# Norm of the last tile ahead of centring, two-deep q, k rows, and the conv norm's variance, root and inverse inside the attention

## The chip, the cores and the metric

The kernel runs on one core of a Trainium2 chip. Its engines are TensorE (PE; its weight loads are shown as PEld), VectorE (DVE), ScalarE (ACT), GpSimd (POOL) and SyncE (SP, which here only issues transfers). They run side by side, each through its own list of instructions, and meet at semaphores. The metric is the device time of the whole program in microseconds. Layers, tiles, heads and sums are counted from 0 in what follows, except that "layer 1" and "layer 2" are the two layers in order.

## The reference, cut to what matters

Two layers of a decoder over 512 prompt rows and 8 sampled rows (one new token for each of 8 sequences with 512 cached positions). All is float32. In each layer:

```python
q, k, v, a, gt = split(rmsnorm(x) @ w_in)          # 512 columns each
q, k = rope(rmsnorm_per_64(q)), rope(rmsnorm_per_64(k))
u = a * sigmoid(gt)
y = depthwise_conv_31(u) + b                       # over time, 512 channels
xc = y - mean(y)                                   # "centring"
cnv = silu(xc * rsqrt(mean(xc * xc) + eps) * g + b)
p = softmax(q k^T / 8), causal                     # 8 sub-heads
att = rmsnorm((p[even] - lam * p[odd]) @ v)        # 4 heads
x = x + concat(att, cnv) @ w_out
x = x + hier_moe(rmsnorm(x))                       # 16 experts, 2 per row
```

The sampled rows use the cached keys and values, which are fetched page by page; k, v and the last rows of u are outputs too.

## The kernel before, in words

Nothing is planned by a tool: the order of work on each engine is the order in which it is written, and every dependency is a semaphore. One loop runs over the two layers; inside, rows go in tiles of 128 (four prompt tiles) and a small tile with the 8 sampled rows, which is done first. So i = 0 is the sampled tile, and i = 1 to 4 are prompt tiles 0 to 3.

The part that the change touches lies between the gated input of the convolution and the output projection of each layer.

- DVE does the convolution (31 taps, two channel groups at a time, L1478) and between its pieces `rows_norm(i)`: it reads q and k of tile i from two PSUM banks, divides by the root, multiplies by the norm's weights (`head_rows`; "head multiplies" below), applies the rotation, and leaves the rows in `qk_rows`. TensorE turns them (`turn_qk`), ACT stores the keys to memory and copies the turned rows (`keys_out`).
- `qk_rows` is one deep: `rows_norm(i)` waits until the key store of tile i-1 has landed (`k_out`) and, from i = 2, until TensorE has turned it. It lies in the first half of `probs`; ACT's squares (`qk_sq`) and the scratch of the rotation (`rope`) share the other half, so ACT waits for the rotation of the tile before (`qsq_read`).
- For the sampled rows, the scores against the cached keys are made beside this: TensorE spreads the query of sequence b over all partitions, ACT copies it (`replicate(b)`), POOL multiplies four pages by it (L1317), DVE sums the products (`score_sums(b)`, L1539). The products have two places, so POOL waits for the sums of b-2. `replicate(b)` has two places too, and waits for POOL's product b-2.
- The norm of the convolution: TensorE sums over channels (`means`), DVE subtracts (`centre`, L1521), ACT squares (`squares_of_conv`), TensorE sums again (`variances`), ACT takes the root, DVE inverts it (L1530) and multiplies (`normalise`). All of that stands ahead of the attention. `variances` uses banks 2 and 3, which scores 1 need.
- The attention has 16 steps n, one per tile and head: `scores` on TensorE, `softmax_a` on DVE (causal mask, maximum, a scaling of the two maxima at L1605), `exps` on ACT, `softmax_b` on DVE (the weights of the two sub-heads are combined, L1618; "weighting" below), `turn_att` on TensorE, `weights_out` on ACT, `values` on TensorE. DVE does softmax_a two steps ahead. The sampled rows' own attention is inserted at fixed n, and from n = 8 its cached values are fetched and multiplied, one sequence per step. ACT's copy `weights_out(0)` reuses the memory of `replicate`, and so waits for POOL's last product. After the last values x is fetched again and the experts' weights begin to load.

L1382 is the helper for all two-tensor operations of DVE, L599 that for all turns on TensorE, L1059 that for the roots on ACT.

Of the kernel before, what the change touches and what calls it, by code (L numbers as in the profile page):

```python
# [46 lines left out]
CH = 4  # L47
# [16 lines left out]
MAX_SPILL = 8  # L64
SPILL_J = 4
# [128 lines left out]
def hybrid_step(nc, a, o, x_rows, xn_rows):  # L194
# [17 lines left out]
    with ExitStack() as ctx:  # L212
# [30 lines left out]
        qk_rows = probs[:, 0:2, :]  # L243
        qk_sq = probs[:, 2:4, :]
# [42 lines left out]
        rope = qk_sq[:, 0, :].rearrange("p (s n) -> p s n", s=4)  # L287
# [79 lines left out]
        qsq_read = sem("qsq_read")  # L367
        qk_free = sem("qk_free")
        qk_ok = sem("qk_ok")
        k_out = sem("k_out")  # L370
# [110 lines left out]
        def _(sp):  # L481
# [21 lines left out]
            with sp.Fori(0, DEPTH) as l:  # L503
# [45 lines left out]
                sp.dma_start(x[0:DEC, 4, :], x_rows[SEQ:TOK, :]).then_inc(x_again, 16)  # L549
                weights = (w_gate, w_up, w_down)  # L550
# [41 lines left out]
            sp.wait_ge(k_out, DEPTH * 80)  # L592
# [3 lines left out]
        def _(pe):  # L596
# [10 lines left out]
            with pe.Fori(0, DEPTH) as l:  # L607
# [74 lines left out]
                def turn_qk(i):  # L682

                    pe.wait_ge(qk_ok, l * TILES + i + 1)
                    if i >= 2:
                        pe.wait_ge(qkt_ok, l * SAMPLE + i - 1)
                    for j in range(2):
                        for h in range(HEADS):
                            mm = turn(bank[5 + j][:, h * P:(h + 1) * P], qk_rows[:, j, h * P:(h + 1) * P], P)
                    mm.then_inc(qkt_ps, 1)  # L690
# [34 lines left out]
                def variances():  # L725
                    pe.wait_ge(csq_ok, l + 1)
                    for c in range(CH):
                        pe.matmul(bank[2][:, :], ones, sq_conv[:, c, :], start=(c == 0), stop=(c == CH - 1))
                    for c in range(CH):
                        mm = pe.matmul(bank[3][:, 0:DEC], ones, u_smp[:, c, :], start=(c == 0), stop=(c == CH - 1))  # L730
# [12 lines left out]
                variances()  # L743
# [4 lines left out]
                def scores(n):  # L748
                    qt, h = items[n]
                    if n == 1:  # L750
                        pe.wait_ge(std_ok, l + 1)
                    if n == 0:
                        pe.wait_ge(qkt_ok, l * SAMPLE + SAMPLE)
                        pe.wait_ge(qk_free, l * TILES + TILES)
                    if n >= 2:
                        pe.wait_ge(exp_ok, l * 16 + n - 1)
                    width = (qt + 1) * P
                    for j in range(2):
                        mm = pe.matmul(bank[2 * (n % 2) + j][:, 0:width], qk_t[64 * j:64 * j + 64, 0, h, cols(qt)],  # L759
                                       qk_t[64 * j:64 * j + 64, 1, h, 0:width], start=True, stop=True)  # L760
                    mm.then_inc(s_ps, 1)
# [32 lines left out]
                def sampled_scores():  # L794

                    pe.wait_ge(dec_in, l + 1)
                    pe.sem_inc(pe_tick, 1)
# [29 lines left out]
                pe.wait_ge(rep_ok, l * DEC + DEC)  # L827
                scores(0)
                scores(1)
                for n in range(16):  # L830
# [225 lines left out]
        def _(act):  # L1056
# [5 lines left out]
            with act.Fori(0, DEPTH) as l:  # L1062
# [55 lines left out]
                def squares(i):  # L1118
# [4 lines left out]
                    if i >= 1:  # L1123
                        act.wait_ge(qsq_read, l * TILES + i)
                    else:
                        act.wait_ge(st_ps, l + 1)
# [5 lines left out]
                    act.drain()  # L1132
                    root(rs[0:n, 0:16], ss[0:n, 0:16], 1.0 / HD, n).then_inc(qsq_ok, 1)
# [4 lines left out]
                def keys_out(i):  # L1138
# [4 lines left out]
                    act.dma_start(dst.rearrange("a p n -> (a p) n"), qk_rows[0:n, 1, :]).then_inc(k_out, 16)  # L1143
# [37 lines left out]
                act.activation(rs_conv[:, 0:SEQ], bank[2][:, :], ACT.Sqrt, bias=cs("eps"), scale=1.0 / AW)  # L1181
                act.activation(rs_conv[:, SEQ:TOK], bank[3][:, 0:DEC], ACT.Sqrt, bias=cs("eps"), scale=1.0 / AW)\
                    .then_inc(std_ok, 1)
                replicate(7)
                keys_out(TILES - 1)

                def exps(n):
# [3 lines left out]
                    if n == 0:  # L1191
                        act.wait_ge(k_out, l * 80 + 80)
# [38 lines left out]
                act.wait_ge(cn_ok, l + 1)  # L1231
# [148 lines left out]
        def _(v):  # L1380
# [26 lines left out]
            with v.Fori(0, DEPTH) as l:  # L1407
# [74 lines left out]
                def rows_norm(i):  # L1482
# [6 lines left out]
                    if i >= 1:  # L1489
                        v.wait_ge(k_out, l * 80 + 16 * i)  # L1490
                    if i >= 2:
                        v.wait_ge(qkt_ps, l * SAMPLE + i - 1)
                    for j in range(2):
                        last = tt(qk_rows[0:n, j, :].rearrange("p (h d) -> p h d", d=HD),
# [4 lines left out]
                    for j in range(2):  # L1499
                        q4 = qk_rows[0:n, j, :].rearrange("p (h d) -> p h d", d=HD)  # L1500
                        tt(q4, q4, head_rows[0:n, j:j + 1, :].to_broadcast([n, SUBS, HD]), ALU.mult)
                    v.drain()
                    both = qk_rows[0:n, :, :].rearrange("p s (h d) -> p (s h) d", d=HD)
# [12 lines left out]
                    v.engine_nop().then_inc(qsq_read, 1)  # L1516
# [10 lines left out]
                def normalise():  # L1527
# [4 lines left out]
                    tt(conv[:, :, :], conv[:, :, :], rs_conv.unsqueeze(1).to_broadcast([P, CH, TOK]), ALU.mult)\  # L1532
                        .then_inc(cn_ok, 1)
# [31 lines left out]
                v.tensor_copy(q_smp, qk_rows[0:DEC, 0, :]).then_inc(q_smp_ok, 1)  # L1565

                tt(qk_new, qk_rows[0:DEC, 0, :], qk_rows[0:DEC, 1, :], ALU.mult)
# [102 lines left out]
                softmax_a(1)  # L1670
                for n in range(16):
# [337 lines left out]
```

## Time and profile before

| | us |
|---|---|
| median of 3 runs | 1558.29 (1557.93 to 1560.68) |
| the profiled execution | 1560.4 |
| its span | 1558.6 |
| TensorE busy | 1289.2 (83%) |
| VectorE busy | 646.5 (41%) |
| ScalarE busy | 234.5 (15%) |
| GpSimd busy | 151.7 (10%) |

The span is the time from the first to the last instruction that the profile shows; the time of an execution has a little more around it. Busy shares are means over the whole program. TensorE's is high because of the experts, which take more than half of the span, while from the convolution to the middle of the attention of each layer VectorE is the busier engine. In a timeline each row is a run of like instructions in order of time: start, busy time or extent in us, engine, line, operation, what it writes and reads, how many, and in square brackets how long the engine was idle before and what released it.

### The profile page before, as it was taken

How to read it: one execution, taken by the hardware profiler on the slowest of the kernel's cores; microseconds unless marked ns; L12 is line 12 of the kernel's file. 1: busy time of each engine (PE TensorE's matmuls, PEld its weight loads, DVE VectorE, ACT ScalarE, POOL GpSimd, SP SyncE). 2: the span in 40 equal slices, each digit the busy share in tenths (PEclk: the TensorE clock that was granted, in tenths of full speed). 3: DMA queues.
4: the chain of work that ended last, by engine and by line, in shares of the span. 5: the costliest groups of instructions: out<-in, count | busy, mean ns of one | idle time of the engine just before them, and what ended most of it. 6: DMA issues, size and time to landing. Idle time of an engine off the chain costs nothing.

```text
span 1558.6 us, 15148 instructions
## 1 busy us (share of the span) xinstructions
PE 1289.2 (83%) x4582; PEld 613.2 (39%) x4582; DVE 646.5 (41%) x1404; ACT 234.5 (15%) x736; POOL 151.7 (10%) x80
## 2 busy tenths in 40 slices
PE   1999983789739998999739999648995599999994
PEld 1553441334424443444325544323443244434441
DVE  2479988642362111111035799887324321111110
ACT  2002232321100000000020113233301000000000
POOL 0001322000000110110100022400000001111001
PEclk9999995699859999999969999857997699999997
DMA  7700233166343999899475013323832459999983
GB/s 254 289 1 29 68 122 121 56 230 255 110 182 122 320 384 384 328 386 363 91 253 221 0 58 98 96 89 108 299 161 83 187 202 359 381 336 391 386 293 89
DMA packets 102113, 318.96 MB, mean 205 GB/s; under 512 B 10488, under 2 KB 11058, under 8 KB 101932
## 3 DMA queue, kind: packets, MB, share of 16 engines
q1 hardware_dynamic: 84066, 275.49, 47.4%
q0 software_dynamic: 8048, 26.35, 7.1%
q10 hardware_dynamic: 9914, 16.09, 3.0%
q8 instruction: 40, 0.66, 0.2%
q14 instruction: 45, 0.37, 0.1%
HBM read 294.88 MB, written 33.87 MB: 211 GB/s over the span
## 4 chain that ended last, share of the span: by engine, by line
PE 52%; DVE 19%; DMA 12%; DVEq 8%; issue 5%; ACT 1%; ACTq 1%; SPq 1%; POOL 0%; POOLq 0%
PE bank L968 19%; PE bank L992 9%; PE bank L640 8%; PE bank L884 7%; DMA w_last<-in_w_up 5%; PE bank L599 4%; DVE conv L1478 4%; DVEq L1480 3%; DVE probs L1382 2%; DVE sc_dec L1539 2%; DMA x_rows<-qk_t,rows_g 2%; DVE conv L1462 1%; DVE conv L1382 1%; DVE u_t L1382 1%; DMA x<-in_w_up 1%
## 5 line engine op out<-in xcount | busy, mean ns | idle before, releaser
L968 PE MATMUL bank<-ring,probs 128*128 128x512 f32 (+1 forms) x736 | 308.0, 612 | 11.7 <-DMA w_last<-in_w_up 7.6
L671 PE MATMUL bank<-ring,feat 128*128 128x512 f32 (+1 forms) x480 | 182.0, 594 | 1.6 <-ACT v_rows L1122 1.6
L968 PEld LDWEIGHTS bank<-ring,probs 128*128 128x128 f32 (+1 forms) x736 | 119.2, 178 | 160.4 <-issue 152.1
L1382 DVE TENSOR_TENSOR probs<-bank,vec_g 128x512 f32<-128x512 f32 x52 | 33.7, 686 | 353.7 <-PE bank L599 353.7
L640 PE MATMUL bank<-feat,ring 128*128 128x512 f32 x256 | 140.1, 641 | 2.2 <-DVE feat L1382 2.2
L992 PE MATMUL bank<-ring,v_rows 128*128 128x512 f32 (+1 forms) x320 | 126.9, 593 | 1.5 <-ACT v_rows L1267 1.5
L671 PEld LDWEIGHTS bank<-ring,feat 128*128 128x128 f32 (+1 forms) x480 | 74.9, 170 | 102.3 <-issue 102.2
L1317 POOL TENSOR_TENSOR w_last<-x 128x2048 f32<-128x2048 f32 x16 | 73.5, 4610 | 399.8 <-ACT x L1157 293.0
L1478 DVE SCALAR_TENSOR_TENSOR conv<-u_t,conv_w,conv 128x512 f32<-128x512 f32 x120 | 105.4, 919 | 5.2 <-issue 0.9
L1904 DVE TENSOR_SCALAR qk_t<-bank,gate 128x512 f32<-128x512 f32 x26 | 19.5, 751 | 196.9 <-PE bank L997 196.9
L1342 POOL DMA_INDIRECT x_rows<-qk_t,rows_g x32 | 49.6, 1551 | 515.3 <-DVE qk_t L1904 468.9
L1462 DVE SCALAR_TENSOR_TENSOR conv<-u_t,conv_w,conv 128x512 f32<-128x512 f32 x120 | 90.2, 751 | 17.3 <-issue 13.2
L599 PE MATMUL bank<-const,qk_t 128*128 128x128 f32 (+1 forms) x210 | 33.9, 306 | 71.7 <-DMA probs<-in_conv_w 56.0
L968 PE MATMUL bank<-w_last,probs 128*64 128x512 f32 (+1 forms) x160 | 84.5, 610 | 0.4 <-DMA x<-in_w_up 0.4
L992 PEld LDWEIGHTS bank<-ring,v_rows 128*128 128x128 f32 (+1 forms) x320 | 52.0, 180 | 63.8 <-issue 63.6
L641 PEld LDWEIGHTS bank<-feat,ring 128*128 128x128 f32 x256 | 49.0, 192 | 62.0 <-issue 62.0
L1331 POOL DMA_INDIRECT qk_t<-xn_rows,rows_g x26 | 27.0, 1040 | 476.1 <-DVEq L1884 425.6
L884 PE MATMUL bank<-w_last,feat 128*128 128x512 f32 (+1 forms) x160 | 68.2, 616 | 0.0
L884 PE MATMUL bank<-ring,feat 128*128 128x512 f32 (+1 forms) x160 | 64.2, 597 | 0.0
L599 PE MATMUL bank<-const,probs 128*128 128x128 f32 (+1 forms) x152 | 31.1, 330 | 38.8 <-DVE probs L1618 38.7
L759 PE MATMUL bank<-qk_t 64*128 64x128 f32 (+3 forms) x128 | 37.4, 680 | 26.2 <-ACT probs L1196 23.7
L599 PEld LDWEIGHTS bank<-const,qk_t 128*128 128x128 f32 (+1 forms) x210 | 28.4, 210 | 72.7 <-issue 71.8
(246 smaller groups left out, 1427.2 us busy)
## 6 DMA issues: line engine op xcount, KB each, us to landing
ring<-in_w_gate SPq DMA_DIRECT2D x24, 2048.0 KB, 21.1
ring<-in_w_up SPq DMA_DIRECT2D x22, 2048.0 KB, 20.8
ring<-in_w_down SPq DMA_DIRECT2D x20, 2048.0 KB, 12.2
ring<-in_w_in SPq DMA_DIRECT2D x10, 2048.0 KB, 17.8
x<-in_cache_k SPq DMA_DIRECT2D x64, 256.0 KB, 3.1
x<-in_cache_v SPq DMA_DIRECT2D x64, 256.0 KB, 2.9
feat<-in_w_down SPq DMA_DIRECT2D x8, 2048.0 KB, 20.7
w_last<-in_w_gate SPq DMA_DIRECT2D x6, 2048.0 KB, 16.0
```

The costliest lines, as they stand in the source:

```text
L599: return pe.transpose(dst, src, ident[0:rows, 0:rows])
L640: pe.matmul(main[:, :], w, feat[:, k, 0:SEQ], start=(k == 0), stop=(k == KC - 1))
L641: mm = pe.matmul(smp, w, feat[:, k, SEQ:TOK], start=(k == 0), stop=(k == KC - 1))
L671: mm = pe.matmul(dst[j][rows_at(t, j), :], feat[:, k, cols(t)], ring[:, 2 + j, k * AW:(k + 1) * AW], start=(k == 0), stop=(k == KC - 1))
L884: mm = pe.matmul(bank[2 * (t % 2) + j][rows_at(t, j), :], feat[:, k, cols(t)], w[:, (k % 4) * D + j * AW:(k % 4) * D + (j + 1) * AW], star ...
L968: mm = pe.matmul(bank[2 + 2 * b + j][rows, :], xe_t[:, b, k, rows], slots[s][:, k * F:(k + 1) * F], start=(k == 0), stop=(k == KC - 1))
L992: mm = pe.matmul(bank[j][rows, :], hid_t[:, b, k, rows], slots[s][:, k * D + j * F:k * D + (j + 1) * F], start=(k == 0), stop=(k == FC - 1))
L1317: pool.tensor_tensor(qk_prod[:, half, :, :], pages[:, half * 4:half * 4 + 4, :], q_rep[:, half:half + 1, :].to_broadcast([P, PAGES, AW]), ...
L1342: pool.indirect_dma_start(out=x_rows[:, :], out_offset=bass.IndirectOffsetOnAxis(ap=rows_g[0:n, at:at + 1], axis=0), in_=ye[0:n, b, :], in ...
L1382: return v.tensor_tensor(out, in0, in1, op)
L1462: v.scalar_tensor_tensor(acc, u_t[:, c, bass.ds(w, SEQ)], conv_w[:, c, bass.ds(w, 1)], acc, ALU.mult, ALU.add)
L1478: v.scalar_tensor_tensor(conv[:, k, 0:SEQ], u_t[:, k, bass.ds(w, SEQ)], conv_w[:, k, bass.ds(w, 1)], conv[:, k, 0:SEQ], ALU.mult, ALU.add)
```

## The change

It does five things. (1) `qk_rows` gets two places and moves from `probs` to slot 1 of the weight ring, which is empty at that time; `qk_sq` and `rope` move there too, each with its own place. The key store has a semaphore for each place, and the waits for it move: `rows_norm(i)` waits for the store and the turn of tile i-2, ACT no longer waits before its squares or its first exponentials, and SP waits for the stores before it loads the experts' weights. (2) The norm of the last tile comes before the centring, and TensorE turns tile 3 in its list ahead of the means. (3) `variances` moves from ahead of the attention to step 1 of it, in banks 5 and 7, and the root to step 3 on ACT; a dummy exponential is put ahead of the last `keys_out`. (4) The inverse comes at step 9, and the multiplication in two halves at steps 10 and 13. (5) `score_sums(5)` comes behind the second softmax_a.

```diff
-        qk_rows = probs[:, 0:2, :]
-        qk_sq = probs[:, 2:4, :]
+        qk_rows = ring[:, 1, 0:4 * AW].rearrange("p (b s n) -> p b s n", b=2, s=2)
+        qk_sq = ring[:, 1, 4 * AW:6 * AW].rearrange("p (s n) -> p s n", s=2)
-        rope = qk_sq[:, 0, :].rearrange("p (s n) -> p s n", s=4)
+        rope = ring[:, 1, 6 * AW:7 * AW].rearrange("p (s n) -> p s n", s=4)
...
# SP, after the second reload of x, and at the end of the program
+                for b in range(2):
+                    sp.wait_ge(k_out[b], 16 * K_OUTS[b] * l + 16 * K_OUTS[b])
...
# TensorE
                 def variances():
                     pe.wait_ge(csq_ok, l + 1)
+                    pe.wait_ge(rep_ok, l * DEC + DEC)
                     for c in range(CH):
-                        pe.matmul(bank[2][:, :], ones, sq_conv[:, c, :], ...)
+                        pe.matmul(bank[5][:, :], ones, sq_conv[:, c, :], ...)
...
-                    if i == TILES - 1:
-                        means()
                     spread(2 * i - 2)
                     turn_qk(i - 1)
-                variances()
+                means()
                 spread(7)
                 turn_qk(TILES - 1)
                     if n == 1:
-                        pe.wait_ge(std_ok, l + 1)
+                        pe.wait_ge(xc_ok, l + 1)
...
                     if n >= 1:
                         values(n - 1)
+                    if n == 1:
+                        variances()
...
# ACT
-                    if i >= 1:
-                        act.wait_ge(qsq_read, l * TILES + i)
                     ... squares of the tile ...
+                    if i >= 1:
+                        act.wait_ge(qk_free, l * TILES + i)
...
-                    if i == TILES - 1:
-                        squares_of_conv()
                     replicate(2 * i - 2)
                     keys_out(i - 1)
-                act.wait_ge(var_ps, l + 1)
-                ... the two roots ...
+                act.activation(small[:, 20:21], cs("eps"), ACT.Exp)
+                keys_out(TILES - 1)
+                squares_of_conv()
                 replicate(7)
-                keys_out(TILES - 1)
...
+                    if n == 3:
+                        root_of_conv()
# DVE
-                    if i >= 1:
-                        v.wait_ge(k_out, l * 80 + 16 * i)
                     if i >= 2:
-                        v.wait_ge(qkt_ps, l * SAMPLE + i - 1)
+                        v.wait_ge(k_out[i % 2], 16 * K_OUTS[i % 2] * l + 16 * (i // 2))
+                    if i >= 3:
+                        v.wait_ge(qkt_ps, l * SAMPLE + i - 2)
...
                 score_sums(3)
+                rows_norm(4)
                 centre()
-                rows_norm(4)
                 score_sums(4)
-                score_sums(5)
-                normalise()
...
                 softmax_a(0)
                 softmax_a(1)
+                score_sums(5)
...
+                    if n == 9:
+                        inverse_of_conv()
+                    if n == 10 or n == 13:
+                        normalise(0 if n == 10 else 2)
```

## Rows read from the trace of the kernel before

**Rows 1.** The page: the chain that ended last, shares of the span by line.

```profile
PE bank L968 19%; PE bank L992 9%; PE bank L640 8%; PE bank L884 7%; DMA w_last<-in_w_up 5%; PE bank L599 4%; DVE conv L1478 4%; DVEq L1480 3%; DVE probs L1382 2%; DVE sc_dec L1539 2%; DMA x_rows<-qk_t,rows_g 2%; DVE conv L1462 1%; DVE conv L1382 1%; DVE u_t L1382 1%; DMA x<-in_w_up 1%
```

**Rows 2.** Busy time by stretch: length, PE, PEld, DVE, ACT, POOL, clock, DMA, GB/s.

```profile
220.00:244.00 24.00, 9.79 (x42) 5.51 (x41) 20.86 (x25) 6.29 (x13) 16.43 (x4) 0.75 0.53 161
244.00:300.00 56.00, 30.58 (x110) 16.57 (x110) 41.98 (x157) 16.82 (x57) 0.00 (x0) 0.53 0.18 63
300.00:338.00 38.00, 32.68 (x164) 15.73 (x165) 21.05 (x66) 13.58 (x31) 0.00 (x0) 0.86 0.56 160
```

**Rows 3.** Timeline of DVE, layer 1, last sums to softmax 4.

```profile
220.62 2.28 DVE L1521 SCALAR_TENSOR_TENSOR conv<-bank,conv 128x2048 f32<-128x2048 f32 x1
...
225.76 1.29 DVE L1382 TENSOR_TENSOR probs<-bank,rs 128x512 f32<-128x512 f32 x2 [2.60 <-DMA out_k_prompt<-probs]
...
230.39 4.84 DVE L1539 TENSOR_REDUCE sc_dec<-w_last 128x8 f32<-128x512 f32 x8 [0.23 <-issue]
235.15 3.39 DVE L1530 RECIPROCAL ring<-ring 128x520 f32<-128x520 f32 x1
238.61 5.53 DVE L1382 TENSOR_TENSOR conv<-conv,ring 128x2080 f32<-128x2080 f32 x1
244.07 0.48 DVE L1382 TENSOR_TENSOR bank<-bank,const 128x128 f32<-128x128 f32 x2
...
248.25 0.35 DVE L1618 SCALAR_TENSOR_TENSOR probs<-probs,tmp 128x128 f32<-128x128 f32 x1
...
252.89 0.50 DVE L1382 TENSOR_TENSOR bank<-bank,const 128x128 f32<-128x128 f32 x2
```

**Rows 4.** Timeline of POOL, layer 1, its multiplications.

```profile
147.87 4.83 POOL L1317 TENSOR_TENSOR w_last<-x 128x2048 f32<-128x2048 f32 x1 [145.31 <-ACT x L1157]
...
187.18 9.44 POOL L1317 TENSOR_TENSOR w_last<-x 128x2048 f32<-128x2048 f32 x2 [25.99 <-DVE sc_dec L1539]
...
218.48 8.99 POOL L1317 TENSOR_TENSOR w_last<-x 128x2048 f32<-128x2048 f32 x2 [21.86 <-DVE sc_dec L1539]
233.00 8.96 POOL L1317 TENSOR_TENSOR w_last<-x 128x2048 f32<-128x2048 f32 x2 [5.53 <-DVE sc_dec L1539]
```

**Rows 5.** The chain in order of time: start, us, what; convolution steps beside POOL.

```profile
148.41 4.84 DVE conv L1478
...
189.57 2.68 DVE conv L1478
```

**Rows 6.** Groups of DVE instructions by shape: count, busy us, mean ns, idle before.

```profile
L1904 DVE TENSOR_SCALAR qk_t<-bank,gate 128x512 f32<-128x512 f32 x26 | 19.5, 751 | 196.9 <-PE bank L997 196.9
...
L1421 DVE TENSOR_SCALAR x<-x,rs 128x1024 f32<-128x1024 f32 x8 | 5.5, 747 | 0.2
```

**Rows 7.** Timeline of PE: means, variances (layer 1, then 2), scores 4.

```profile
214.36 3.70 PE L720 MATMUL bank<-conv,const 128*128 128x512 f32 x8
...
225.40 5.29 PE L728 MATMUL bank<-u_t,const 128*128 128x512 f32 x8 [4.47 <-ACT u_smp L1170]
230.52 0.95 PE L730 MATMUL bank<-u_smp,const 128*128 128x8 f32 x8
...
251.62 1.23 PE L759 MATMUL bank<-qk_t 64*128 64x256 f32 x4
...
995.74 5.82 PE L728 MATMUL bank<-u_t,const 128*128 128x512 f32 x8 [4.47 <-ACT u_smp L1170]
```

**Rows 8.** Timeline of ACT: table before the first exponential, copy of turned weights 0.

```profile
245.46 1.28 ACT L1196 ACT_TABLE_LOAD   x1 [10.79 <-DVE mx L1605]
...
249.17 0.28 ACT L1209 ACTIVATE x<-bank 128x128 f32<-128x128 f32 x1 [0.91 <-PE bank L599]
```

**Rows 9.** Timeline of DVE: softmax 12 and 14 of layer 1, 12 of layer 2.

```profile
305.03 0.50 DVE L1382 TENSOR_TENSOR bank<-bank,const 128x128 f32<-128x128 f32 x2 [2.21 <-PE bank L759]
...
313.70 0.50 DVE L1382 TENSOR_TENSOR bank<-bank,const 128x128 f32<-128x128 f32 x2 [1.62 <-PE bank L759]
...
1075.24 0.50 DVE L1382 TENSOR_TENSOR bank<-bank,const 128x128 f32<-128x128 f32 x2 [3.23 <-PE bank L759]
```

More of the change, by code:

```diff
@@ L64 @@
 MAX_SPILL = 8
+K_OUTS = ((TILES + 1) // 2, TILES // 2)
 SPILL_J = 4
@@ L591, in _ @@
             sp.wait_ge(v_out, DEPTH * 80)
-            sp.wait_ge(k_out, DEPTH * 80)
+            for b in range(2):
+                sp.wait_ge(k_out[b], DEPTH * 16 * K_OUTS[b])
         @block.tensor
@@ L688, in turn_qk @@
                         for h in range(HEADS):
-                            mm = turn(bank[5 + j][:, h * P:(h + 1) * P], qk_rows[:, j, h * P:(h + 1) * P], P)
+                            mm = turn(bank[5 + j][:, h * P:(h + 1) * P], qk_rows[:, i % 2, j, h * P:(h + 1) * P], P)
                     mm.then_inc(qkt_ps, 1)
@@ L726, in variances @@
                     pe.wait_ge(csq_ok, l + 1)
+                    pe.wait_ge(rep_ok, l * DEC + DEC)
                     for c in range(CH):
-                        pe.matmul(bank[2][:, :], ones, sq_conv[:, c, :], start=(c == 0), stop=(c == CH - 1))
+                        pe.matmul(bank[5][:, :], ones, sq_conv[:, c, :], start=(c == 0), stop=(c == CH - 1))
                     for c in range(CH):
-                        mm = pe.matmul(bank[3][:, 0:DEC], ones, u_smp[:, c, :], start=(c == 0), stop=(c == CH - 1))
+                        mm = pe.matmul(bank[7][:, 0:DEC], ones, u_smp[:, c, :], start=(c == 0), stop=(c == CH - 1))
                     mm.then_inc(var_ps, 1)
@@ L796, in sampled_scores @@
                     pe.wait_ge(dec_in, l + 1)
+                    pe.wait_ge(std_ok, l + 1)
                     pe.sem_inc(pe_tick, 1)
@@ L825, in sampled_values @@
                     mm.then_inc(v_used, 1)
-                pe.wait_ge(rep_ok, l * DEC + DEC)
                 scores(0)
@@ L1179, in _, with root_of_conv @@
                         replicate(2 * i - 1)
-                act.wait_ge(var_ps, l + 1)
-                act.activation(rs_conv[:, 0:SEQ], bank[2][:, :], ACT.Sqrt, bias=cs("eps"), scale=1.0 / AW)
-                act.activation(rs_conv[:, SEQ:TOK], bank[3][:, 0:DEC], ACT.Sqrt, bias=cs("eps"), scale=1.0 / AW)\
-                    .then_inc(std_ok, 1)
+                act.activation(small[:, 20:21], cs("eps"), ACT.Exp)
+                keys_out(TILES - 1)
+                squares_of_conv()
                 replicate(7)
-                keys_out(TILES - 1)
+                def root_of_conv():
+                    act.wait_ge(var_ps, l + 1)
+                    act.activation(rs_conv[:, 0:SEQ], bank[5][:, :], ACT.Sqrt, bias=cs("eps"), scale=1.0 / AW)
+                    act.activation(rs_conv[:, SEQ:TOK], bank[7][:, 0:DEC], ACT.Sqrt, bias=cs("eps"), scale=1.0 / AW)\
+                        .then_inc(std_ok, 1)
                 def exps(n):
@@ L1229, in _ @@
                 act.wait_ge(dec_o, l + 1)
-                act.wait_ge(cn_ok, l + 1)
+                act.wait_ge(cn_ok, l * 2 + 2)
                 for c in range(CH):
@@ L1488, in rows_norm @@
                     v.drain()
-                    if i >= 1:
-                        v.wait_ge(k_out, l * 80 + 16 * i)
                     if i >= 2:
-                        v.wait_ge(qkt_ps, l * SAMPLE + i - 1)
+                        v.wait_ge(k_out[i % 2], 16 * K_OUTS[i % 2] * l + 16 * (i // 2))
+                    if i >= 3:
+                        v.wait_ge(qkt_ps, l * SAMPLE + i - 2)
                     for j in range(2):
-                        last = tt(qk_rows[0:n, j, :].rearrange("p (h d) -> p h d", d=HD),
+                        last = tt(qk_rows[0:n, i % 2, j, :].rearrange("p (h d) -> p h d", d=HD),
                                   bank[2 * (i % 2) + j][rows_at(t, j), :].rearrange("p (h d) -> p h d", d=HD),
@@ L1531, in normalise @@
                     v.drain()
-                    tt(conv[:, :, :], conv[:, :, :], rs_conv.unsqueeze(1).to_broadcast([P, CH, TOK]), ALU.mult)\
-                        .then_inc(cn_ok, 1)
+                def normalise(two):
+                    part = conv[:, two:two + 2, :]
+                    tt(part, part, rs_conv.unsqueeze(1).to_broadcast([P, 2, TOK]), ALU.mult).then_inc(cn_ok, 1)
                 def score_sums(b):
@@ L1564, in _ @@
                 rows_norm(0)
-                v.tensor_copy(q_smp, qk_rows[0:DEC, 0, :]).then_inc(q_smp_ok, 1)
-                tt(qk_new, qk_rows[0:DEC, 0, :], qk_rows[0:DEC, 1, :], ALU.mult)
+                v.tensor_copy(q_smp, qk_rows[0:DEC, 0, 0, :]).then_inc(q_smp_ok, 1)
+                tt(qk_new, qk_rows[0:DEC, 0, 0, :], qk_rows[0:DEC, 0, 1, :], ALU.mult)
                 v.drain()
```

17 lines of the change are left out of this document (6 added, 11 removed).

## The prediction

> **What bounds the kernel now.** I read the page first, for the share of the whole: the two lines of the experts' matmuls alone are 28% of the chain that ended last, and the change does not touch them [rows 1]. What it does touch lies between the end of the convolution and the softmax of each layer, so the next view was a table of stretches [rows 2]. There VectorE (DVE) works 20.9 of 24.0 us while TensorE works 9.8, and in the first part of the attention DVE works 42.0 of 56.0 us at a granted clock of 0.53. Only in the last part is TensorE the busier one, 32.7 us against 21.1. DVE's own timeline [rows 3] then shows the chain link by link: last sums of the scores, centring, norm of the last tile, two more sums, inverse, normalisation (5.53 us), first softmax. One wait stands in it, 2.60 us for the store of the keys of the tile before. Times below are those of layer 1 in the profiled execution; layer 2 repeats them within 0.1 us up to the softmax.
>
> **How GpSimd (POOL) and DVE meet.** This decides the sum, so I read it with care. POOL's multiplication takes 4.5 us and starts whenever a pair of score sums is read [rows 4]. [...] POOL runs 147.87 to 152.70, and a convolution step (0.75 us when nothing is in its way) started at 148.41 takes 4.84: end of POOL plus 0.55. Another at 189.57 took 2.68: it got in between the two operations of a POOL pair that began at 187.18, and that pair took 9.44 us, not 8.99 [rows 4, 5]. The normalisation at 238.61 is this too: centring, as large, takes 2.28 us, and 5.53 is what is left of POOL (to 241.96) plus its own 2.2. Operations with one SBUF tensor go on: centring (one input in PSUM), score sums and the reciprocal in the same stretch keep their time [rows 3].
>
> [...]
>
> **The change, part by part** (layer 1).
>
> 1. Rows two deep, store waits moved. The 2.60 us wait goes [rows 3]. What is late next: DVE reaches the norm of the last tile at 220.6, and its head multiplies at about 222.4 (0.5 us for the inverse of the roots and 1.3 for the two multiplies out of PSUM). POOL is then in its first operation (to 222.98). The first multiply ends 222.98 + 0.55 = 223.5, POOL's pair is stretched to 218.48 + 9.44 = 227.9, the second multiply ends at 228.5, and the rotation (1.7 us) at 230.2. Before, it was 230.3. So the removed wait gives 0.1 us.
> 2. Order. Centring (2.3 + gap) and sums 4 (2.4) follow: softmax 0 starts at 235.1, against 244.07. The gain is sums 5 (2.4), inverse (3.4) and normalisation (5.5), no longer ahead, less centring (2.4), which now is: 8.9, with item 1 9.0.
> 3. First softmax. Sums 4 release POOL's seventh product, 235.2 to 239.7, while softmax 0 runs. Its additions and reductions touch PSUM. Its last step, a tensor-by-scalar of 2 elements from SBUF to SBUF, is of a kind no row shows beside POOL. [...] Bounds: 0, and the rest of POOL, 239.7 - 236.3 = 3.4. I take 3.4. Then softmax 0 ends at 239.8, softmax 1 at 241.1, sums 5 at 243.5.
> 4. Sums 5 release POOL's last product: 243.6 to 248.2. The weighting of head 0 combines two SBUF tensors at about 244.2, and stands until 248.2 + 0.3 = 248.5. Before it ended at 248.60 [rows 3]. The copy of the turned weights on ACT needs the same product and comes no later. All 9.0 us are spent: 3.4, 2.4 for sums 5, and 4.0 of lock, less 1.0 that DVE waited there for the first exponential, whose table (1.28) is now loaded while ACT is idle [rows 8]. Net -0.1.
> 5. Variances on TensorE, behind the values of head 0. Before they took 225.40 to 231.47 in layer 1 and, with the same small ones of 0.95 behind, 6.6 us in layer 2 [rows 7], mean 6.3, partly at the lower clock; then they stood beside DVE work, now nothing covers them. DVE has two steps in hand (softmax 3, weighting 2), 250.65 to 252.84, and TensorE's own turn, values and scores filled exactly these 2.2 us [rows 3, 7]. Scores 4 stand behind the variances, and softmax 4 waits for them: +6.3. [...]
> 6. Root on ACT at step 3: two short activations, about 1 us, and two table loads of 1.28 [rows 8]. ACT works 16.8 of 56 us in that stretch [rows 2], the root stands before the weighting of head 4, and the second load falls under DVE's finishing of rows (about 6 us). Zero; without that cover 3.5.
> 7. Inverse 3.4 and two halves of the normalisation (1.2 each, POOL idle by then) at steps 9, 10, 13. At steps 9 and 10 4.7 us are added; before softmax 12 and 14 DVE sits idle 2.21 + 1.62 in layer 1, and before softmax 12 3.23 in layer 2 [rows 9]. The half at step 13 falls where TensorE is the busier engine [rows 2]. Left: about +1.0. Bounds: 0 and 5.9.
> 8. Covered: TensorE turns tile 3 before the means (4.5 us), which still end at 221.5, 8.7 us before centring. On ACT replicate 6 waits for POOL (222.98), then a copy and a table load, all before 230; squares of the convolution end at 235, 16 us before the variances. SP waits for the key stores a hundred microseconds after they landed. Loads of the cached values move with the product they wait for, and steps 8 on are 40 us away.
>
> Per layer -0.1 + 6.3 + 1.0 = 7.2, two layers 14.4. Behind the attention everything (reload of x, experts' weights) waits for its last values, so nothing takes it back. The profiled execution took 1560.4 us, span 1558.6; the median of the three runs is 1558.29. A difference of 14.4 on the median: 1572.7, I say 1572.5.
>
> [...]
>
> **Rivals.**
> - *The small step is not held* (27 in 100). Then item 3 costs 0, softmax 0 ends 236.4, sums 5 240.1, POOL's last product 244.7, weighting 244.9: -3.7 in place of -0.1. Per layer 3.6, in all +7.2: 1565.5. [...]
> - *Faster: the lock does not bite in the new order* (10 in 100), since the head multiplies get the port between POOL's operations. The norm ends at 225.3, centring 227.8, sums 4 230.3, softmax 0 starts 13.8 early. The last product then ends near 240.4 (two operations from about 231.4, when I expect its fetched keys), the copy of the turned weights follows it 8.8 earlier than at 249.17 [rows 8], variances from 241.8 to 248.1, scores 4 done 3.5 early, +1.0 later: -2.5 per layer, 1553.3. It decides if the norm of the last tile takes under 7 us. Against it: the locked steps of the trace of before [rows 5]; none went on beside a POOL operation.
> - *Worse* (9 in 100): variances all at 1.2 GHz (+2.9) or nothing of item 7 absorbed (+4.9): 1578 to 1582.
> - *Nothing else moves* (4 in 100): DVE's idle in the attention takes more than I see, 1558.
>
> **How the numbers follow.** The first case has 50 in 100, own range 1569 to 1577 (clock of the variances). The range 1556 to 1578 leaves out the faster case and most of the worse: some 18 in 100. A repetition can tell 0.2%, 3 us, from no change. Faster by that: the faster case and a little, 0.12. Same: 0.08. Slower 0.80.
>
> **What would show it.** DVE's timeline: no wait for the key store, but a head multiply of the last tile of about 4.5 us; first softmax near 235; its two-element step at 3.4 us or at 0.17 (first case or first rival); DVE idle of about 6 us before softmax 4, released by TensorE; normalisation halves at 1.2 us. I am wrong if the weighting of head 0 ends well before 245, if variances run in under 4.6 us or beside DVE work, or if the idle before softmax 12 and 14 stays as it is.

## The result, and the profile after

The changed kernel takes 1568.8 us (median of 7 runs, 1562.99 to 1570.47), the kernel before 1559.09 in 7 runs beside it. The ratio is 1.0060, 95% interval 1.0045 to 1.0076: slower by 9.7 us. Forecast was 1572.5, in 1556 to 1578. The profiled execution took 1569.81 us, span 1567.9, 9.4 more than before. TensorE is busy 82% (83% before), VectorE 42% (41%).

The table of stretches after, same columns and stretches as [rows 2]:

```profile
220.00:244.00 24.00, 7.49 (x34) 4.72 (x32) 22.64 (x36) 8.74 (x22) 12.72 (x4) 0.64 0.47 145
244.00:300.00 56.00, 31.16 (x113) 17.92 (x117) 39.38 (x127) 17.47 (x52) 4.04 (x1) 0.59 0.19 65
300.00:338.00 38.00, 29.57 (x160) 14.38 (x153) 29.77 (x84) 12.16 (x29) 0.00 (x0) 0.80 0.51 159
```

POOL now works 4.04 us behind 244, where it had none, and DVE has 8.7 us more to do in the last stretch, 5.9 of it the inverse and the halves. DVE's timeline, layer 1, answers [rows 3]:

```profile
220.95 1.29 DVE L1388 TENSOR_TENSOR ring<-bank,rs 128x512 f32<-128x512 f32 x2 [0.21 <-issue]
222.33 5.99 DVE L1388 TENSOR_TENSOR ring<-ring,head_rows 128x512 f32<-128x512 f32 x2
...
229.99 2.29 DVE L1526 SCALAR_TENSOR_TENSOR conv<-bank,conv 128x2048 f32<-128x2048 f32 x1
...
234.67 0.49 DVE L1388 TENSOR_TENSOR bank<-bank,const 128x128 f32<-128x128 f32 x2
...
235.79 3.63 DVE L1611 TENSOR_SCALAR mx<-mx 128x2 f32<-128x2 f32 x1
...
240.45 0.17 DVE L1611 TENSOR_SCALAR mx<-mx 128x2 f32<-128x2 f32 x1
240.94 2.46 DVE L1547 TENSOR_REDUCE sc_dec<-w_last 128x8 f32<-128x512 f32 x4 [0.32 <-issue]
...
243.62 0.26 DVE L1621 TENSOR_SCALAR tmp<-tmp,zs,small 128x1 f32<-128x1 f32 x1
243.97 4.22 DVE L1624 SCALAR_TENSOR_TENSOR probs<-probs,tmp 128x128 f32<-128x128 f32 x1
...
257.51 0.50 DVE L1388 TENSOR_TENSOR bank<-bank,const 128x128 f32<-128x128 f32 x2 [5.09 <-PE bank L762]
...
306.16 3.39 DVE L1535 RECIPROCAL ring<-ring 128x520 f32<-128x520 f32 x1
310.82 0.49 DVE L1388 TENSOR_TENSOR bank<-bank,const 128x128 f32<-128x128 f32 x2
312.82 1.23 DVE L1388 TENSOR_TENSOR conv<-conv,ring 128x1040 f32<-128x1040 f32 x1
```

and POOL's, which answers [rows 4]:

```profile
218.35 9.42 POOL L1323 TENSOR_TENSOR w_last<-x 128x2048 f32<-128x2048 f32 x2 [21.82 <-DVE sc_dec L1547]
234.90 4.50 POOL L1323 TENSOR_TENSOR w_last<-x 128x2048 f32<-128x2048 f32 x1 [7.12 <-DVE sc_dec L1547]
243.55 4.49 POOL L1323 TENSOR_TENSOR w_last<-x 128x2048 f32<-128x2048 f32 x1 [4.16 <-DVE sc_dec L1547]
```

Read the two together. The step at 235.79 writes two elements and takes 3.63 us; it ends 0.02 us after POOL's operation (234.90 + 4.50 = 239.40). Such a standstill of DVE until POOL's product ends is called the lock below. The same step 4.7 us later, with POOL idle, takes 0.17. The weighting at 243.97 ends 0.15 us after POOL's last product. So softmax 0 starts 9.4 us earlier than before, and the weighting of head 0 ends at 248.19 against 248.60: all of it is gone. Then 5.09 us of idle for the scores behind the variances, which is the loss. TensorE's timeline there, layer 1 and 2, answers [rows 7]:

```profile
251.07 4.98 PE L733 MATMUL bank<-u_t,const 128*128 128x512 f32 x8
255.88 0.95 PE L735 MATMUL bank<-u_smp,const 128*128 128x8 f32 x8
256.76 0.70 PE L762 MATMUL bank<-qk_t 64*128 64x256 f32 x4
...
1022.61 4.91 PE L733 MATMUL bank<-u_t,const 128*128 128x512 f32 x8
```

I measured each stretch between two marks that exist in both kernels (layer 1, layer 2, us against before): sums 2 to softmax 0 -9.27, -9.29; softmax 0 to the end of weighting 0 +8.99, +8.97; from there to softmax 4 +5.03, +4.97; softmax 4 to the output projection -0.40, +2.44. Sum +11.4. The profiled difference is 9.4. The rest lies in stages whose work is the same in both: from the output projection of layer 1 to the first convolution step of layer 2 the changed kernel takes 3.0 us less (491.3 against 494.3), and behind the output projection of layer 2 1.1 us more. The twelve traces of this document spread over 491.1 to 496.7 us in the first of these stretches, so that is no gain of the change.

### The profile page after: what moved, and what is told of

Same layout as the page of the kernel before. It is cut to its first block, busy times and chain, and to the rows that moved or that the text cites. A ratio compares the mean times of both kernels' runs of the same rounds, so it can differ in the third digit from the quotient of the medians.

```text
span 1567.9 us, 15144 instructions
## 1 busy us (share of the span) xinstructions
PE 1287.4 (82%) x4582; PEld 613.3 (39%) x4582; DVE 664.6 (42%) x1406; ACT 240.1 (15%) x742; POOL 152.5 (10%) x80
## 4 chain that ended last, share of the span: by engine, by line
PE 53%; DVE 19%; DMA 11%; DVEq 9%; issue 4%; ACT 1%; ACTq 1%; SPq 0%; POOL 0%; POOLq 0%
PE bank L973 19%; PE bank L997 9%; PE bank L644 8%; PE bank L889 7%; DMA w_last<-in_w_up 5%; PE bank L603 4%; DVE conv L1484 4%; DVEq L1486 3%; DVE ring L1388 2%; DVE sc_dec L1547 2%; DMA x_rows<-qk_t,rows_g 2%; DVE conv L1388 1%; DVEq L1607 1%; DVE u_t L1388 1%; DMA x<-in_w_up 1%
## 5 line engine op out<-in xcount | busy, mean ns | idle before, releaser
L675 PE MATMUL bank<-ring,feat 128*128 128x512 f32 (+1 forms) x480 | 185.2, 616 | 1.6 <-ACT v_rows L1127 1.6
L603 PE MATMUL bank<-const,probs 128*128 128x128 f32 (+1 forms) x88 | 22.1, 363 | 60.4 <-DVE probs L1624 60.4
L889 PE MATMUL bank<-ring,feat 128*128 128x512 f32 (+1 forms) x160 | 64.2, 597 | 0.0
L997 PE MATMUL bank<-feat,v_rows 128*128 128x512 f32 (+1 forms) x128 | 56.5, 594 | 0.0
## 6 DMA issues: line engine op xcount, KB each, us to landing
ring<-in_w_down SPq DMA_DIRECT2D x20, 2048.0 KB, 11.8
```

Of the source, the lines that this page charges most:

```text
L603: return pe.transpose(dst, src, ident[0:rows, 0:rows])
L675: mm = pe.matmul(dst[j][rows_at(t, j), :], feat[:, k, cols(t)], ring[:, 2 + j, k * AW:(k + 1) * AW], start=(k == 0), stop=(k == KC - 1))
L889: mm = pe.matmul(bank[2 * (t % 2) + j][rows_at(t, j), :], feat[:, k, cols(t)], w[:, (k % 4) * D + j * AW:(k % 4) * D + (j + 1) * AW], star ...
L997: mm = pe.matmul(bank[j][rows, :], hid_t[:, b, k, rows], slots[s][:, k * D + j * F:k * D + (j + 1) * F], start=(k == 0), stop=(k == FC - 1))
```

## The experiments

Ratios are to the kernel before, run on the same chip, with their 95% intervals. "A scaling step" is the L1611 step above.

**One element at a time, softmax 0.** Is the small step held because it has two elements?

```diff
-  v.tensor_scalar(mx[:, n % 2, 0:2], mx[:, n % 2, 2:4], -SCALE, None, ALU.mult)
+  # n == 0: columns 0 and 1 in two instructions of one element each
```

> The changed kernel, with the scaling of the two maxima in softmax 0 written as two steps of one element each instead of one step of two. Theory (the two-element step reads in two streams and is held by GpSimd's product, the one-element steps beside GpSimd in the changed kernel kept 0.15 to 0.26 us): softmax 0 ends near 236.0 instead of 239.4, sums 5 release GpSimd's last product 3.4 us earlier, weighting 0 ends near 244.7 instead of 248.1; 3.4 us less per layer, 6.8 in all, so 2 to 3 us over the kernel before instead of 9.5. Rival (the step only waited for something else that ends then, or the lock takes any SBUF step): the first scaling step takes 3.5 us as before and the time stays 9 us over. A second rival: the step gets through but DVE's next two-input step is held longer by as much: same time, weighting held 7 us.

1566.76 us, 1.0043 (1.0028 to 1.0057). No trace shows the two streams of this theory; what the traces show is how long the steps take. DVE's timeline of this kernel:

```profile
236.49 0.15 DVE L1612 TENSOR_SCALAR mx<-mx 128x1 f32<-128x1 f32 x1
236.56 0.14 DVE L1613 TENSOR_SCALAR mx<-mx 128x1 f32<-128x1 f32 x1
...
238.15 1.97 DVE L1615 TENSOR_SCALAR mx<-mx 128x2 f32<-128x2 f32 x1 [0.46 <-issue]
```

POOL runs 235.59 to 240.09 here. One element passes beside it in 0.15 us. But softmax 1's two elements now arrive while POOL still works, and stand until 240.1. A lock taken away in one place was waiting in the next: 1.6 us per layer instead of 3.4 at the end of the weighting. At softmax 4 only 1.1 and 1.2 are left, because the variances took longer here than in the changed kernel (5.51 and 5.34 us against 4.98 and 4.91):

```profile
250.15 5.51 PE L733 MATMUL bank<-u_t,const 128*128 128x512 f32 x8
```

The interval overlaps that of the changed kernel, so what this edit gains is read from the trace and not from the times.

**Variances in two parts.**

```diff
-  if n == 1: variances()
+  if n == 2 or n == 3: variances(n - 2)    # channel groups 0, 1, then 2, 3
-  if n == 3: root_of_conv()
+  if n == 4: root_of_conv()
```

> The changed kernel, with the variances in two parts behind the values of steps 2 and 3 (two channel groups each, the sampled columns in the second) and the root at step 4. Theory (in step 1 TensorE keeps DVE waiting 5.1 us for scores 4, since DVE has only 2.2 us of work in hand there; in steps 2 and 3 it has score sums to do, about 5 us each): the idle of 5.1 us before softmax 4 falls to under 0.7, per layer 4 to 5 us less, 8 to 10 in all, so within 2 us of the kernel before. Rival (the attention is held by a chain that does not run through these scores, so a wait removed is found again before softmax 5 or 6): time stays 7 to 10 us over the kernel before, with new idle of 3 us or more before softmax 5 and 6.

1557.29 us, 0.9990 (0.9976 to 1.0005). DVE and TensorE of this kernel:

```profile
250.34 0.35 DVE L1626 SCALAR_TENSOR_TENSOR probs<-probs,tmp 128x128 f32<-128x128 f32 x1
250.74 0.50 DVE L1390 TENSOR_TENSOR bank<-bank,const 128x128 f32<-128x128 f32 x2
```

```profile
251.44 2.17 PE L733 MATMUL bank<-u_t,const 128*128 128x512 f32 x4
253.54 0.70 PE L764 MATMUL bank<-qk_t 64*128 64x256 f32 x4
255.67 0.33 PE L603 MATMUL bank<-const,probs 128*128 128x128 f32 x1 [1.43 <-DVE probs L1626]
```

The wait ahead of softmax 4 is gone in both layers and none takes its place: behind the first half TensorE again waits for DVE (1.43). That is the loss of the change in one edit: 11.5 us between medians, 10.9 between ratios, and 5.0 us per layer at softmax 4.

**Centring first again**, the rest as changed.

```diff
+  centre()
   rows_norm(4)
-  centre()
   score_sums(4)
```

> The changed kernel, with centring ahead of the norm of the last tile again and the means ahead of the turn of tile 3 on TensorE, as before the change. Theory (the norm's head multiplies are held by GpSimd until 227.9 in either order, so the place behind them is dearer than the place ahead): the norm ends at 230.2 to 230.6 as now, centring is done in the held time, softmax 0 starts 2.0 to 2.4 us earlier and so does GpSimd's product that the sums release; 4 to 5 us less in all, 5 us over the kernel before. Rival (the order of the two makes no difference, what is ahead is added behind): 9 to 10 us over, norm ends at 232.5.

1565.13 us, 1.0037 (1.0021 to 1.0054). The head multiplies now start 2.3 us later, take 3.86 in place of 5.99, and the norm ends at 230.0 as in the changed kernel. POOL's seventh product starts 2.06 earlier, so softmax 0's scaling step takes 2.15 in place of 3.63. The two orders reach the end of the norm by different waits. Softmax 0 itself comes only 0.6 us earlier, and not the 2.0 to 2.4 of the forecast, since DVE waits 1.41 us for the scores:

```profile
224.63 3.86 DVE L1389 TENSOR_TENSOR ring<-ring,head_rows 128x512 f32<-128x512 f32 x2
...
234.10 0.50 DVE L1389 TENSOR_TENSOR bank<-bank,const 128x128 f32<-128x128 f32 x2 [1.41 <-PE bank L763]
...
235.24 2.15 DVE L1612 TENSOR_SCALAR mx<-mx 128x2 f32<-128x2 f32 x1
```

At the end of the weighting 2.0 us per layer are won, since POOL starts sooner. At softmax 4 1.0 and 1.3 of them are left, because the variances took 5.98 and 5.68 us here:

```profile
249.04 5.98 PE L733 MATMUL bank<-u_t,const 128*128 128x512 f32 x8
```

The medians differ by 3.7 us, with intervals that overlap; the forecast was 4 to 5.

**Rows two deep alone.** Before, with only the new place of the rows and its waits (the multiplication of the conv norm is written as two halves, in its old place).

> The kernel before with the two-deep rows in the ring slot and the moved waits for the key stores alone: order of work as before, variances, root, inverse and normalisation ahead of the attention. Theory (the 2.60 us wait for the store stood inside the time that GpSimd holds the head multiplies anyway): within 1 us of the kernel before, the two head multiplies together 4 us instead of 1.5. Rival (the wait was on the path): 5 us faster.

1554.41 us, 0.9968 (0.9955 to 0.9982). Where the store wait of 2.60 us stood, a held multiply stands, 2.5 us longer than its 1.3; softmax 0 comes no earlier (+0.06, +0.05):

```profile
221.46 1.29 DVE L1382 TENSOR_TENSOR ring<-bank,rs 128x512 f32<-128x512 f32 x2 [0.22 <-issue]
222.84 3.87 DVE L1382 TENSOR_TENSOR ring<-ring,head_rows 128x512 f32<-128x512 f32 x2
```

Two smaller gains stand elsewhere. ACT's first exponential no longer waits for the key stores, and its table is loaded in idle time, before its data are there (compare [rows 8], where the load came behind the wait):

```profile
233.44 1.28 ACT L1196 ACT_TABLE_LOAD   x1
243.91 0.37 ACT L1196 ACTIVATE probs<-bank,mx 128x128 f32<-128x128 f32 x1 [9.20 <-DVE mx L1609]
```

That gives 0.7 us per layer. And the norm of prompt tile 1 lost a wait too: from its start to the sums behind it 4.84 us, not 5.30. Together 2.4 us in two layers. The ratio says 5 us (2.8 to 7.0 by its interval), so the forecast of the whole, within 1 us of before, was wrong, though its theory about the 2.60 us wait holds. What the rest is stays open.

**Inverse and multiplication late, alone.** Before, with steps 9, 10 and 13 of the change.

> The kernel before with one part of the change: the inverse of the conv norm's roots goes to step 9 of the attention and the multiplication, in two halves, to steps 10 and 13. The variances and the root stay ahead of the attention, sums 4 and 5 stay ahead of the first softmax. Theory: softmax 0 starts 8.9 us earlier, near 235.2, and runs into POOL's last two products (233.0 to 242.0 in the trace of before). Its scaling step of two elements is held until the first of them ends (near 237.5), the same step of softmax 1 until the second ends (near 242), and the weighting of head 0 ends near 243.1 against 248.6: 5.5 us earlier. The inverse and the halves later in the attention cost 1.0 us. So 4.5 us less per layer, 9 us less in all, about 0.994 of before. Rival: inverse and halves cost their whole 5.9 us in the attention, and nothing is won: the same time as before.

1548.57 us, 0.9930 (0.9917 to 0.9944). The weighting of head 0 comes 5.5 and 5.7 us earlier, all later steps together cost 0.7 per layer. POOL runs 231.40 to 240.37 here, and softmax 1's scaling step stands to its end:

```profile
235.55 0.39 DVE L1607 TENSOR_SCALAR mx<-mx 128x2 f32<-128x2 f32 x1
...
236.98 3.42 DVE L1607 TENSOR_SCALAR mx<-mx 128x2 f32<-128x2 f32 x1
```

So this part of the change is worth some 10 us (8.7 to 12.9 by the interval) if sums 4 and 5 keep their place and the variances stay out of the attention.

**Inverse and multiplication left out of the changed kernel.**

> The changed kernel without the inverse of the conv norm's roots and without the multiplication by it (that work is left out; the conv branch goes on unnormalised). It measures what the inverse (3.4 us) and the two halves (1.2 us each) cost inside the attention. Theory: 1.0 us per layer, the rest lies beside other work: 2 us less than the changed kernel in all, some 7.5 us over the kernel before. Rival: all 5.9 us stand on the path: 12 us less than the changed kernel, 2 us under the kernel before. In the trace: DVE's idle before softmax 12 and 14 is back by the first theory.

1568.15 us, 1.0049 (1.0033 to 1.0064); the changed kernel had 1.0060. Between ratios that is 1.7 us, with intervals that overlap, and not the rival's 12. The rows reach the experts with other values here, but the stretch from the output projection of layer 1 to the convolution of layer 2 took 493.5 us, within the range of the other traces. The idle time that covered the work is there again: 1.75 and 0.65 us before softmax 12 and 14 in layer 1 and, in layer 2:

```profile
1080.49 0.50 DVE L1388 TENSOR_TENSOR bank<-bank,const 128x128 f32<-128x128 f32 x2 [1.99 <-PE bank L762]
...
1090.18 0.50 DVE L1388 TENSOR_TENSOR bank<-bank,const 128x128 f32<-128x128 f32 x2 [2.65 <-PE bank L762]
```

**Inverse in the held time.** Before, with two-deep rows, one-element scaling in softmax 0 and 1, and:

```diff
   score_sums(4); score_sums(5)
-  normalise()
   softmax_a(0); softmax_a(1)
+  inverse_of_conv()      # a reciprocal: goes on beside POOL
   softmax_b(0)           # the weighting would have stood here
```

> The order of before (last tile's norm behind the centring, variances and root ahead of the attention) with four edits: rows two deep; sums 4 and 5 stay ahead of the first softmax; the scaling of the maxima of softmax 0 and 1 in steps of one element; the inverse behind softmax 1 and ahead of the weighting of head 0, in the time for which POOL's last product would hold that weighting; halves of the multiplication at steps 10 and 13. Theory: nothing of two elements or two SBUF inputs meets a product before the weighting, the weighting of head 0 ends near 242.3 (before: 248.6) and the halves cost nearly nothing: 6.3 us less per layer, 12.6 us less in all, near 0.992 of before. Rival: POOL's last product is what ends last there, whatever stands on DVE beside it, and starts no earlier than before: the weighting ends near 244 at best, and with the halves at 2.4 us only 2 us per layer are won, 0.997 of before.

1543.45 us, 0.9905 (0.9891 to 0.9920): 15 us faster than before. DVE has no held step in the attention; POOL's pair runs 230.69 to 239.66, and the weighting starts free right behind it:

```profile
234.65 0.14 DVE L1608 TENSOR_SCALAR mx<-mx 128x1 f32<-128x1 f32 x1
...
236.22 3.39 DVE L1529 RECIPROCAL ring<-ring 128x520 f32<-128x520 f32 x1
...
240.34 0.35 DVE L1623 SCALAR_TENSOR_TENSOR probs<-probs,tmp 128x128 f32<-128x128 f32 x1
```

From sums 2 on, the weighting comes 5.6 and 5.3 us earlier than before, not 6.3. From sums 2 to the output projection both layers together take 12.9 us less; the rest of the 15 lies elsewhere. Read this beside the run with the inverse and multiplication late alone: there the weighting came 5.5 and 5.7 us earlier with the inverse at step 9, two-element steps and one-deep rows, and that kernel is already 0.9930 of before. What the other edits add to it is 3.0 us from sums 2 to the output projection; between the ratios the intervals touch, and which of the edits it is was not separated.

**Two elements again**, in that kernel.

```diff
-  # n <= 1: two scalings of one element
+  v.tensor_scalar(mx[:, n % 2, 0:2], mx[:, n % 2, 2:4], -SCALE, None, ALU.mult)
```

> The kernel with the inverse in the held time, with one thing undone: the scaling of the maxima of softmax 0 and 1 is again one step of two elements each, 0.17 us of work. Theory: softmax 0's step stands until POOL's seventh product ends (0.7 us), softmax 1's until the last product ends, 3 us, and the inverse, 3.4 us, now follows instead of lying beside that product: the weighting of head 0 ends 3.4 us later, 6.7 us more in all, 0.995 of before. Rival: the order of the inverse did it all and the two small steps are worth nothing: 0.9905 of before, as with steps of one element.

1554.41 us, 0.9981 (0.9967 to 0.9996). Two instructions per layer, 0.17 us of work each, decide 6.1 us in the trace (3.2 and 3.0 from softmax 0 to the weighting):

```profile
236.59 3.42 DVE L1606 TENSOR_SCALAR mx<-mx 128x2 f32<-128x2 f32 x1
239.92 3.39 DVE L1529 RECIPROCAL ring<-ring 128x520 f32<-128x520 f32 x1
```

The difference of the ratios is more, 12 us; at least 7 with both intervals against it. The forecast, 0.995, lies below the interval. From softmax 4 to the output projection, with the same work, this kernel takes 84.2 us in each layer and the one with one element 82.5: that is 3.4 us more, and no run shows why.

**All that paid, on top of the change.** Centring, sums 4, norm of the last tile, sums 5; variances in two parts ahead of the attention; one-element scaling; inverse in the held time.

> All parts that paid in the first runs, on top of the change: rows two deep; centring ahead of the norm of the last tile, with sums 4 between them; sums 5 behind that norm and ahead of the first softmax; the scaling of the maxima of softmax 0 and 1 in steps of one element; the variances in two parts ahead of the attention, around the turns of tile 3; the root and a dummy exponential behind it; the inverse right before the weighting of head 0, in the time for which POOL's last product would hold that weighting anyway; halves of the multiplication at steps 10 and 13. Theory: only POOL's last product holds DVE once, and the inverse lies in that hold; the weighting of head 0 ends near 241.7 (before: 248.6), the halves cost nearly nothing: 6.6 us less per layer, 13 us less in all, near 0.992 of before. Rival: POOL's products, started later by the order of sums, hold the second convolution norm step or the weighting for longer, and the result is that of the variances in two parts alone, near 0.999 of before.

1544.06 us, 0.9894 (0.9878 to 0.9910), a little faster than the forecast of 0.992. It is level with the kernel of the inverse in the held time. With sums 4 between centring and norm, the head multiplies meet only the last 0.22 us of POOL's pair (to 225.27), take 1.37 us, and have no wait for a key store. (With the inverse late alone they took 1.30 us, since the store wait of 2.93 us kept them until POOL had ended.)

```profile
225.05 1.37 DVE L1386 TENSOR_TENSOR ring<-ring,head_rows 128x512 f32<-128x512 f32 x2
...
232.28 0.50 DVE L1386 TENSOR_TENSOR bank<-bank,const 128x128 f32<-128x128 f32 x2 [1.66 <-PE bank L766]
...
993.20 0.50 DVE L1386 TENSOR_TENSOR bank<-bank,const 128x128 f32<-128x128 f32 x2 [5.12 <-PE bank L766]
```

The weighting comes 6.9 us earlier than before in layer 1, but 3.4 in layer 2, where the second part of the variances stands ahead of scores 0 at a granted clock of 0.50 (3.62 us; in layer 1 at 1.00, 1.88) and DVE waits 5.12.

**The change mended.** The changed kernel with both faults taken out, one-element scaling in softmax 0 and 1 and the variances in two parts.

> The changed kernel with its two faults mended and nothing else touched: the scaling of the maxima of softmax 0 and 1 in steps of one element (the run with that in softmax 0 alone showed softmax 1's step held for 1.97 us instead), and the variances in two parts at steps 2 and 3 of the attention, with the root at step 4. Theory: from the start of softmax 0, POOL's seventh product ends at +4.8, sums 5 end at +5.4, POOL's last product ends at +10.0 and the weighting of head 0 at +10.3, against +13.5 in the changed kernel: 3.2 us per layer. The variances in two parts gave 5.7 us per layer. Together 8.9 us per layer, some 17.8 us under the changed kernel and 8 us under the kernel before, 0.995 of it. Rival: what the small steps no longer wait, the weighting waits instead, and the result is that of the variances in two parts alone, 0.999 of before.

1551.58 us, 0.9967 (0.9957 to 0.9978). From softmax 0 to the end of the weighting 10.2 us in both layers (forecast 10.3; the changed kernel 13.5), no wait ahead of softmax 4. Against the variances in two parts alone the trace gives 3.3 us per layer, the ratios 0.0023, 3.6 us in all, with intervals that touch. The rival, that the weighting waits for what the small steps no longer do, falls. The whole fell short of the forecast: 0.995 lies just below the interval. One held step is left, the weighting, and sums 5 kept their time beside POOL (232.48 to 236.98):

```profile
235.19 2.46 DVE L1549 TENSOR_REDUCE sc_dec<-w_last 128x8 f32<-128x512 f32 x4
...
238.22 4.22 DVE L1630 SCALAR_TENSOR_TENSOR probs<-probs,tmp 128x128 f32<-128x128 f32 x1
```

## Why the prediction was right

The sign, the mechanism and the place of each loss were as said; one term was too large. The 1568.8 us lie in the stated range, and just below the 1569 to 1577 of the first case by itself.

1. *Norm of the last tile, worth 0.1.* Right. The head multiplies end at 228.3 (said: 228.5), and POOL's pair is stretched to 9.42 (said: 9.44). The wait was worth nothing there by itself, as the rows two deep alone show. Missed: the norm of prompt tile 1 loses 0.5 us of waits per layer. The changed kernel does not keep that (from the first convolution step to sums 2 it takes 154.14 us, before 154.22); the rows two deep alone do (153.66).
2. *Softmax 0 at 235.1.* It starts at 234.67.
3. *Scaling step held, 3.4.* Held 3.5 (3.63 less 0.17). The forecast took one of its two bounds, 0 and 3.4, without a row of such a step beside POOL; the changed kernel's trace now shows one. That operations with one SBUF tensor go on holds for the three that the prediction names (with POOL idle they took 2.29, 2.46 and 3.39 in the changed kernel) and not for this step, which reads one SBUF tensor of two elements; in steps of 128x1 it took 0.15 beside POOL. The first rival failed on its condition, since the two-element step is held. Its price was about right: with the steps of softmax 0 and 1 both free, the change mended reaches the end of the weighting 3.3 us per layer sooner than the variances in two parts alone, and the rival said 3.6. To free softmax 0's step alone is worth less, since softmax 1's is then caught.
4. *Weighting held, end at 248.5.* 248.19, after 4.22 us, where the weighting of head 1, with POOL idle, took 0.35; net -0.3 in place of -0.1. (The parts named in the prediction add up to 8.8 and not 9.0; its -0.1 comes from the two end times.) ACT's copy of the turned weights waited only for TensorE's turn (248.76).
5. **The mis-sized term: variances +6.3.** They cost 5.0 (5.03, 4.97). I took their time from before, mean 6.3, at a granted clock of 0.73 in layer 1 and 0.68 in layer 2. In the new place they stand right behind the values of head 0, the large matmuls of the variances took 4.98 and 4.91, and the scores behind them were quicker as well (0.70, where [rows 7] has 1.23). The granted clock was 0.52 from 249 to 254 us and 1.00 from 254 to 257. I chose the mean of the two old durations and left out what the scores gain. How much it is was partly luck: with the same variances in the same place, the run with one element in softmax 0 lost 5.6 and 5.4 us there and the run with centring first 6.0 and 5.7. In both the granted clock was at the same two levels (0.50 and 0.52 from 249 to 254, then 1.00), while the variances began at 250.15 and 249.04 and not at 251.07, so more of them ran at the lower one. No run shows the 1.2 GHz of the worse rival or its +2.9: in these three traces the granted clock went down to 0.50, and at most 6.0 us were lost there.
6. *Root, 0.* Right: two table loads of 1.28 us at 264.95 and 268.73, and DVE does not wait for ACT there.
7. *Inverse and halves, +1.0.* The segments give -0.4 and +2.4, mean 1.0; the kernel without them differs by 1.7 us in all, 0.9 per layer. The interval is wider than the number, and the segment from softmax 4 on moves as much by itself (84.8 and 82.3 us before, 82.5 and 83.0 with the rows two deep alone), so the agreement is no proof of the 1.0; the whole 5.9 is excluded.

By the terms as measured: 2 x (-0.3 + 5.0 + 1.0) = 11.4 us; the medians say 9.7 (7.0 to 11.8 by the interval of the ratio), and the forecast was 14.4. The faster rival failed on its condition: the norm of the last tile took 9.4 us (220.50 to 229.86), not under 7. No trace shows the port that it speaks of. No step of 128x128 or more with two SBUF inputs that began beside one of POOL's products in that trace ended before it: the second head multiply began at 223.34, took 4.98 and ended 0.55 us after POOL's pair.

## What to carry to other kernels

When work is pulled forward on an engine that another one can hold up, draw the other engine's busy intervals over the new order and look at every instruction in them, the shortest too: here a step of 0.17 us was held for 3.5, and a reciprocal of 3.39 was not. Look for work that goes on beside such an interval (here the reciprocal, four score sums of 2.46 us, one-element steps of 0.15) and put it there: the same reciprocal cost nothing beside POOL, and 3.2 and 3.0 us per layer once a held step pushed it behind POOL. How much that gives must be measured against the simpler move: of the 15 us of the best order of before, 11 came already with the inverse and the multiplication late. And put work of a covered engine where its next consumer has slack, in pieces no longer than that slack.

## What the runs showed of the hardware

- A tensor-by-scalar of 128x2 elements, SBUF to SBUF, took 0.17 us alone and up to 3.63 beside POOL's multiplication; of 128x1 it took 0.15 beside it (one element at a time, softmax 0). Beside POOL a reciprocal of 128x520 kept its 3.39 us (the inverse in the held time) and four score sums their 2.46 (the change mended).
- Two steps that read two SBUF tensors stood beside POOL's multiplication in the changed kernel: a weighting, 0.35 us with POOL idle, took 4.22 and ended 0.15 us after it; a head multiply, 0.69 in the kernel before with POOL idle (at 181.50), took 4.98 and ended 0.55 after it. A step with three SBUF operands of 128x1 took 0.26 beside it (L1621, at 243.62), and 0.27 with POOL idle (at 249.62).
- In the run with rows two deep alone, without the wait for the key stores ahead of the first exponential, ScalarE's table load came at 233.44, and the exponential, when its data were there, at 243.91. In the kernel before, with that wait, the load came at 245.46, released by the scaling step, and the exponential at 246.75.
- Executions differ where the kernels do not. From the first convolution step of a layer to sums 2 every trace takes 153.6 to 154.2 us, but the convolution of layer 1 begins at 59.7 to 62.8 us, and the stretch with the experts (output projection of layer 1 to convolution of layer 2) takes 491.1 to 496.7. A pair of profiles alone can't judge an edit of 3 us; segments between marks can.
- What the moved variances cost differed between traces. In layer 1 of three of them the granted clock was 0.50 to 0.52 from 249 to 254 us and 1.00 from 254 to 257, and the same variances, begun 2.9, 3.9 or 5.0 us before 254, took 4.98, 5.51 and 5.98 us.
